# The third norm made inside the memory attention's output projection, its second half of columns block by block

**Profiler page.** One profiled execution on the slowest core, in us unless ns is written; L12 is line 12 of the kernel. 1 busy time (PEld: TensorE's weight loads), 2 busy tenths in 40 slices (PEclk: granted clock), 3 DMA queues, 4 the chain that ended last, 5 costly groups with the idle time before them and its releaser, 6 DMA issues.

```text
span 3645.3 us, 32317 instructions
## 1 busy us (share of the span) xinstructions
PE 2870.5 (79%) x8696; PEld 1444.5 (40%) x8696; DVE 2551.0 (70%) x5687; ACT 1504.9 (41%) x3973; POOL 1531.7 (42%) x1176
## 2 busy tenths in 40 slices
PE   7999998888987787777878888776666676666666
PEld 6777445776633333333323333222222222222222
DVE  4554444533577877888788777877787787778776
ACT  3221785423234444554344433433343344334342
POOL 0000110000155554555455555555555655565654
PEclk9999999998999899999999999888988888898988
DMA  2001002312599999999999999999999999999998
GB/s 110 18 18 47 1 1 111 115 50 78 198 418 419 418 418 410 404 416 418 414 411 418 412 411 408 414 408 417 419 401 420 418 411 420 412 414 410 415 413 349
DMA packets 177621, 1156.10 MB, mean 317 GB/s; under 512 B 19984, under 2 KB 22048, under 8 KB 46240
## 3 DMA queue, kind: packets, MB, share of 16 engines
q0 software_dynamic: 147456, 1073.81, 71.7%
q1 hardware_dynamic: 29984, 80.26, 6.1%
HBM read 1149.80 MB, written 4.19 MB: 317 GB/s over the span
## 4 chain that ended last, share of the span: by engine, by line
DMA 40%; PE 11%; ACT 8%; issue 7%; DVE 5%; POOL 2%; POOLq 0%; DVEq 0%; ACTq 0%
DMA early_rows<-in_uv,choice_index 21%; DMA rows<-in_uv,choice_index 18%; PE expert_acc L2636 10%; ACT L2512 2%; ACT L1802 2%; DVE expert_own_acc L2386 1%; POOL early_rows L1902 1%; DVE early_rows L2410 1%; ACT expert_wt L2514 1%; ACT expert_dg L2523 1%; DVE rows L2410 1%; ACT expert_wt L2512 1%; POOL rows L1902 1%; ACT choice_best L1802 1%; PE expert_side L2562 0%
## 5 line engine op out<-in xcount | busy, mean ns | idle before, releaser
L2636 PE MATMUL expert_acc<-early_rows,expert_dg 128*128 128x512 f32 x1756 | 954.3, 679 | 387.8 <-ACT expert_dg L2523 386.1
L1902 POOL DMA_INDIRECT early_rows<-in_uv,choice_index x586 | 850.3, 1451 | 744.1 <-PE expert_acc L2636 403.6
L2636 PE MATMUL expert_acc<-rows,expert_dg 128*128 128x512 f32 x1316 | 728.8, 690 | 287.7 <-ACT expert_dg L2523 286.8
L2410 DVE CUSTOM_DVE_ANT_0 early_rows<-early_rows,expert_xn 128x1024 f32<-128x1024 f32 x586 | 715.8, 1222 | 319.9 <-DMA early_rows<-in_uv,choice_index 316.1
L1902 POOL DMA_INDIRECT rows<-in_uv,choice_index x438 | 631.8, 1442 | 525.2 <-PE expert_acc L2636 300.0
L2512 ACT ACTIVATE expert_wt<-expert_dot 128x1 f32<-128x1 f32 x1024 | 207.5, 203 | 1479.4 <-DVE expert_dot L2410 1478.5
L2636 PEld LDWEIGHTS expert_acc<-early_rows,expert_dg 128*128 128x128 f32 x1756 | 346.5, 211 | 952.0 <-ACT expert_dg L2523 637.9
L2410 DVE CUSTOM_DVE_ANT_0 rows<-rows,expert_xn 128x1024 f32<-128x1024 f32 x438 | 535.4, 1222 | 234.7 <-DMA rows<-in_uv,choice_index 231.9
L2636 PEld LDWEIGHTS expert_acc<-rows,expert_dg 128*128 128x128 f32 x1316 | 264.8, 215 | 723.8 <-ACT expert_dg L2523 483.3
L2523 ACT ACTIVATE expert_dg<-ident,expert_wt 128x128 f32<-128x128 f32 x768 | 308.4, 402 | 25.1
L2514 ACT ACTIVATE expert_wt<-expert_wt,choice_gate 128x1 f32<-128x1 f32 x1024 | 301.3, 294 | 33.4
(11 more groups left out here) (369 smaller groups left out, 3937.7 us busy)
## 6 DMA issues: line engine op xcount, KB each, us to landing
early_rows<-in_uv,choice_index POOLq DMA_INDIRECT x586, 12.2
H<-in_x SPq DMA_DIRECT2D x8, 1024.0 KB, 10.2
pq_w_raw<-in_w_pq SPq DMA_DIRECT2D x16, 512.0 KB, 3.4
expert_w_raw<-in_w_pq SPq DMA_DIRECT2D x32, 256.0 KB, 9.4
rows<-in_uv,choice_index POOLq DMA_INDIRECT x438, 12.2
stick_w_raw<-in_w_feat SPq DMA_DIRECT2D x8, 512.0 KB, 3.3
tok_w_raw<-in_w_tok SPq DMA_DIRECT2D x8, 512.0 KB, 3.8
out_w_raw<-in_w_out SPq DMA_DIRECT2D x8, 512.0 KB, 3.9
```

The lines of the kernel that those rows point to most:

```text
L1902: pool.indirect_dma_start(out=self.rows[R % self.ROWS], out_offset=None, in_=uv, in_offset=bass.IndirectOffsetOnAxis(ap=index, axis=0), bo ...
L2410: nc.vector.tensor_tensor_reduce(rows[R % ROWS][:, 0:D], rows[R % ROWS][:, 0:D], xn[:, :], 1.0, 0.0, ALU.mult, ALU.add, dot[:, h % 2, r:r ...
L2636: last_mm = nc.tensor.matmul(acc[:, h * HALF:(h + 1) * HALF], dg[:, n % DG, :], rows[R % ROWS][:, D + h * HALF:D + (h + 1) * HALF], start= ...
```

**Timings so far.**

| what | value |
|---|---|
| median of 3 runs | 3648.94 us (3647.39 to 3649.08) |
| the profiled execution, its own time | 3647.04 us |
| span of its profile | 3645.3 us |
| PE busy | 2870.5 us (79%) |
| DVE busy | 2551.0 us (70%) |
| ACT busy | 1504.9 us (41%) |
| POOL busy | 1531.7 us (42%) |
| DMA queue 0 (the gathers) | 1073.81 MB, 71.7% of 16 engines' time |
| mean granted TensorE clock | 0.923 |

**Task.**

```python
h = h + mix @ w_out[i]
h = h + _mem_xattn(_rmsnorm(h, g_mem_q[i]), _rmsnorm(mem, g_mem_kv[i]), w_mq[i], w_mkv[i], w_mo[i])
h = h + _peer(_rmsnorm(h, g_ffn[i]), w_pq[i], sub_keys[i], peer_u[i], peer_v[i])   # PEER
return _rmsnorm(h, g_final)

def _rmsnorm(x, g):
    return x * lax.rsqrt(jnp.mean(x * x, axis=-1, keepdims=True) + EPS) * g

# _mem_xattn ends in:   return o @ w_o
# _peer: q = (xn @ w_pq) in 8 heads x 2 parts of 128; s = q . sub_keys; the top 16 of
# 128 x 128 pairs of keys; for each token and head, 16 rows of u and of v_emb are gathered:
#   w = softmax(best) * gelu(u[e] . xn);   out = sum of w * v_emb[e]
```

**Change tried.** A new phase `memory_out_phase` takes the place of the output projection's `token_gemm_phase` and of the third norm's `norm_phase`. It goes through pieces 0 to 3 as before, piece by piece; pieces 4 to 7 it goes through token block by token block, so all four are kept split at once (`split_slots=4`). When a block's second half is added to `H`, its squares, `rstd` (each block by itself, `per=1`), scale, gain, high and low parts are made on ScalarE and VectorE, and its transposes on TensorE: those of block b - 2 after the first piece of block b, those of blocks 2 and 3 after the last matmul. The normed block is written over the block of `y_t` that the projection has used. The first piece of `w_pq` is loaded and split within this phase. `BlocksNorm` can work by groups of blocks and use tiles that lie free; `w_mv`'s raw pieces and the second norm's tiles lie in such tiles too, and `scores` and `choice` move to the other side of SBUF. The squares' unused output goes to SBUF, where it was PSUM.

```diff
 class Weights:
     def highs(self, act, n, j):
         act.wait_ge(self.landed[j % self.R], self.turn(n, j))
-        if n >= 2:
-            act.wait_ge(self.used, self.per * (n + 1))
-        high(self.co.nc, self.hi[:, j % 2, :], self.raw[:, j % self.R, :]).then_inc(self.hi_ready, 1)
+        if n >= self.V:
+            act.wait_ge(self.used, self.per * (n + 3 - self.V))
+        high(self.co.nc, self.hi[:, j % self.V, :], self.raw[:, j % self.R, :]).then_inc(self.hi_ready, 1)
...
+def memory_out_phase(co, parts, nb, w, add, sums, gain, rstd, xs, full):
...
+        @block.tensor
+        def _(pe):
+            def piece(b, n):
+                for q in range(KP):
+                    k = KP * (n % U) + q
+                    last = product(nc, banks[b][:, :], [x[:, k, b * P:(b + 1) * P] for x in parts],
+                                   w.operand(n, slice(q * HALF, (q + 1) * HALF)), k == 0, k == KT - 1)
+                return last
+
+            pe.sem_inc(piece_done, 2 * nb)
+            for n in range(U):
+                pe.wait_ge(w.ready, n + 1)
+                for b in range(nb):
+                    piece(b, n).then_inc(piece_done, 1)
+            for b in range(nb):
+                pe.wait_ge(bank_free, b + 1)
+                for n in range(U, 2 * U):
+                    if b == 0:
+                        pe.wait_ge(w.ready, n + 1)
+                    last = piece(b, n)
+                    if n == U and b >= 2:
+                        norm.turn(pe, b - 2)
+                last.then_inc(piece_done, 1)
+            norm.turn(pe, nb - 2)
+            norm.turn(pe, nb - 1)
+
+        @block.scalar
+        def _(act):
+            act.preload_act_table_set(LN_EXP)
+            link = Chain(act, squared)
+            for n in range(w.pre, w.n):
+                w.highs(act, n, n % U)
+            for b in range(nb):
+                act.wait_ge(bank_free, nb + b + 1)
+                link(nc.scalar.activation(junk[:, :], tok(b), ACT.Square, accum_out=sums[:, b:b + 1]))
+                act.sem_inc(summed, 1)
+                norm.guess(act, b)
+                if b:
+                    norm.high(act, b - 1)
+                norm.scale(act, b)
+                if b == nb - 2:
+                    co.high_of_next(act)
+            norm.high(act, nb - 1)
+
+        @block.vector
+        def _(dve):
+            def empty(c, b):
+                dve.wait_ge(piece_done, 2 * nb + U * nb + (b + 1 if c else b + 1 - nb))
+                add(c, b, banks[b]).then_inc(bank_free, 1)
+
+            for n in range(w.pre, w.n - 1):
+                w.lows(dve, n, n % U)
+            empty(0, 0)
+            w.lows(dve, w.n - 1, (w.n - 1) % U)
+            for b in range(1, nb):
+                empty(0, b)
+            for b in range(nb):
+                empty(1, b)
+                dve.wait_ge(summed, b + 1)
+                norm.variance(dve, b)
+                if b:
+                    norm.take(dve, b - 1)
+                norm.refine(dve, b)
+                if b:
+                    norm.low(dve, b - 1)
+            co.low_of_next(dve)
+            norm.take(dve, nb - 1)
+            norm.low(dve, nb - 1)
+    co.end_phase()
...
-                w_mo = pieces("mo_w", KT, NB // 2, a['w_mo'], cx, raw_slots=2).ahead()
+                w_mo = pieces("mo_w", KT, NB // 2, a['w_mo'], cx, raw_slots=4, split_slots=4).ahead()
                 memory_attention_phase(co, q_a, NB // 2, k_t, v_m, by_block(y_t))
-                token_gemm_phase(co, "memout", by_tokens(y_t), NB // 2, w_mo, add,
-                                 squares=(lambda b: co.H[:, b, :], sums_f, 0, 0))
-        scores = co.sb("scores", [P, NB // 2, 2 * PH, NKEYS])
-        choice = Choice(co, ctx)
-        with ExitStack() as cx:
-            z_a = halves("z_a", HALF, cx)
-            w_pq = pieces("pq_w", 2 * PH, 1, a['w_pq'], cx, raw_slots=2).ahead()
-            norm_phase(co, "ffnnorm", lambda b: co.H[:, b, :], NB // 2, lambda b: gains[:, 3, :], by_block(z_a), rstd[:, 0:NB // 2], sums=sums_f)
+                w_pq.ahead()
+                memory_out_phase(co, y_t, NB // 2, w_mo, add, sums_f, gains[:, 3, :], rstd[:, 0:NB // 2],
+                                 q_a[:, 0:4, :].rearrange("p (s a) t -> p s (a t)", s=2),
+                                 q_a[:, 4:8, :].rearrange("p (s a) t -> p s (a t)", s=2).rearrange(
+                                     "p s (k t) -> p s k t", t=P))
+            scores = co.sb("scores", [P, NB // 2, 2 * PH, NKEYS], side="right")
+            choice = Choice(co, ctx)
             ring = Ring(co, ctx)
             gf = co.sb("gffn", [P, D], side="right")
-            key_scores_phase(co, z_a, w_pq, a['sub_keys'], scores, choice, ring, a['uv'], gf, a['g_ffn'])
+            key_scores_phase(co, y_t, w_pq, a['sub_keys'], scores, choice, ring, a['uv'], gf, a['g_ffn'])
```

More of the change, by code:

```diff
@@ L290, with __init__ @@
 class Weights:
-    def __init__(self, co, name, ctx, n, per, piece, raw_slots=4, U=4, side=None):
+    def __init__(self, co, name, ctx, n, per, piece, raw_slots=4, U=4, side=None, split_slots=2, raw=None):
         self.co, self.n, self.per, self.piece, self.R, self.U = co, n, per, piece, raw_slots, U
@@ L301, in __init__ @@
         self.hi_ready, self.ready, self.used = sem("hi_ready"), sem("ready"), sem("used")
-        self.raw = co.sb(f"{name}_raw", [P, raw_slots, KT * P], ctx=ctx, side=side)
-        self.hi = co.sb(f"{name}_hi", [P, 2, KT * P], F32R, ctx=ctx, side=side)
-        self.lo = co.sb(f"{name}_lo", [P, 2, KT * P], F32R, ctx=ctx, side=side)
+        self.V = split_slots
+        self.raw = co.sb(f"{name}_raw", [P, raw_slots, KT * P], ctx=ctx, side=side) if raw is None else raw
+        self.hi = co.sb(f"{name}_hi", [P, self.V, KT * P], F32R, ctx=ctx, side=side)
+        self.lo = co.sb(f"{name}_lo", [P, self.V, KT * P], F32R, ctx=ctx, side=side)
         self.fetched = False
@@ L351, in lows @@
         dve.wait_ge(self.hi_ready, n + 1)
-        low(self.co.nc, self.lo[:, j % 2, :], self.raw[:, j % self.R, :], self.hi[:, j % 2, :]).then_inc(self.ready, 1)
+        low(self.co.nc, self.lo[:, j % self.V, :], self.raw[:, j % self.R, :], self.hi[:, j % self.V, :]).then_inc(self.ready, 1)
     def operand(self, j, cols):
-        return self.hi[:, j % 2, cols], self.lo[:, j % 2, cols]
+        return self.hi[:, j % self.V, cols], self.lo[:, j % self.V, cols]
 def feature_gemm_phase(co, name, x, width, w, out):
@@ L699, with __init__ @@
 class BlocksNorm:
-    def __init__(self, co, name, cx, tok, nb, gain, place, sums, rstd, S):
+    def __init__(self, co, name, cx, tok, nb, gain, place, sums, rstd, S, per, xs=None, full=None):
         self.co, self.tok, self.nb, self.gain, self.place, self.S = co, tok, nb, gain, place, S
-        self.sums, self.rstd = sums, rstd
+        self.sums, self.rstd, self.per = sums, rstd, per
         (self.var_ready, self.logged, self.guess_ready, self.stepped, self.rstd_ready, self.scaled, self.turned, self.gained,
@@ L711, in __init__, with group, variance, guess @@
         self.var, self.tmp = (co.sb(f"{name}_{n}", [P, nb], ctx=cx) for n in ("var", "tmp"))
-        self.xs = co.sb(f"{name}_xs", [P, S, D], ctx=cx)
-        self.full = co.sb(f"{name}_full", [P, S, KT, P], ctx=cx)
+        self.xs = co.sb(f"{name}_xs", [P, S, D], ctx=cx) if xs is None else xs
+        self.full = co.sb(f"{name}_full", [P, S, KT, P], ctx=cx) if full is None else full
         self.pt = [cx.enter_context(co.nc.psum_tensor(f"{name}_pt{j}", [P, KT, P], F32)) for j in range(S)]
[L716 to L726, removed]
+    def group(self, g):
+        return slice(g * self.per, (g + 1) * self.per)
+    def variance(self, dve, g=0):
+        self.co.nc.vector.tensor_scalar(self.var[:, self.group(g)], self.sums[:, self.group(g)], 1.0 / D, EPS,
+                                        ALU.mult, ALU.add).then_inc(self.var_ready, 1)
+    def guess(self, act, g=0):
+        link = Chain(act, self.logged)
+        link.n = g
+        act.wait_ge(self.var_ready, g + 1)
+        link(self.co.nc.scalar.activation(self.tmp[:, self.group(g)], self.var[:, self.group(g)], ACT.Ln))
+        self.co.nc.scalar.activation(self.rstd[:, self.group(g)], self.tmp[:, self.group(g)], ACT.Exp,
+                                     scale=-0.5).then_inc(self.guess_ready, 1)
+    def refine(self, dve, g=0):
+        link = Chain(dve, self.stepped)
+        link.n = 8 * g
+        dve.wait_ge(self.guess_ready, g + 1)
+        of = self.group(g)
+        rstd_steps(link, self.co.nc, self.sums[:, of], self.var[:, of], self.tmp[:, of], self.rstd[:, of])
         dve.sem_inc(self.rstd_ready, 1)
     def scale(self, act, b):
-        act.wait_ge(self.rstd_ready, 1)
+        act.wait_ge(self.rstd_ready, b // self.per + 1)
         if b >= self.S:
@@ L775, in mixer_out_phase @@
         junk = cx.enter_context(nc.psum_tensor("mixout_junk", [P, D], F32))
```

(40 more changed lines are left out.)

**Effect.** Change in run time: -0.47%.

The kernel with the change took 3631.41 us (median of 5 runs, 3630.44 to 3634.10), the kernel before 3648.37 us (5 runs): a ratio of 0.9953, with a 95% interval of 0.9943 to 0.9964. That is 17.0 us, or 0.47%. The profiled execution's span fell from 3645.3 to 3629.6 us, by 15.7 us.

The account below looks back on a forecast made before the run. Latency, not an engine's work, was taken to bound the kernel where the change acts: a 12.9 us chain plus 1.8 us of moved transposes makes 22.7 become 14.7, 8.0 us saved, giving 3641 us, between 3636 and 3646.

Parts of the forecast that it names:

- The gap: Projection's last matmul to first key matmul: 22.7 us to become 14.7, counting 1.8 of transposes moved; 8.0 us saved.
- transposes moved into TensorE's stream: Two turns of 8 transposes move ahead of the projection's end, about 0.9 us each at full clock, 1.8 in all.
- The single terms: Last block's chain from last projection matmul to first key matmul, summed with small hand-overs to 12.9 us.
- from there to its scale: Last block, square's end to scale: 4.1 us before, put at 4.2 without border and table load but with another gain multiply.
- the phase border and the table load: Between last block's square and scale: the change removes both from the gap; the table load is 1.28 us.
- the other block's gain multiply: On VectorE between the last block's square and scale: another block's gain multiply comes in between, 1.2 us.
- The way to the other side: TensorE stalls in the projection's second half, works it off at low clock, gathers' rhythm worsens: 3657 us; slower given 0.03.
- a shift of the keys should shift the end by as much: Expert stage starts from the keys and keeps DMA queues about 99% busy, so the keys' shift passes to the end.

**Why the prediction was wrong, and where it was right.**

The time forecast was 3641 us, between 3636 and 3646; it was 3631.4. The kernel became 17.0 us faster, where 8.0 were forecast.

**The gap.** The forecast was that the 22.7 us between the projection's last and the keys' first matmul would come to 12.9 us, with 1.8 us of transposes moved into TensorE's stream ahead of it, 8.0 us saved in all. The gap measured 12.6 us, and the phase takes 47.0 us to its last matmul (802.07 to 849.1) where it took 45.2 (802.87 to 848.1), so 1.8 more. Gap and transposes make 8.3 us; the phase also began 0.8 us earlier in the profiled execution, and the key phase took 0.6 us more to the first gather, which came 8.5 us earlier. The saving of this step held, in part by luck, as the next paragraph shows.

**The single terms.** The forecast's gap was a sum of eight terms: to the end of the last block's square 2.1 us, from there to its scale 4.2, the scale 1.1, its turn (the transposes) 2.0, its gain multiply 1.2, high part 1.1, low part 1.2, and 0.8 to the first key matmul. They add up to 13.7 us and not to the 12.9 that were written, so by its own terms the step saved 7.2 us and not 8.0. The measured gap came near 12.9 by luck, because one term was mis-sized the other way. To the square's end 2.1 us were put and 2.1 measured; from there to the scale 4.2 put and 2.9 measured; from the scale to the gain multiply 3.1 put and 3.3 measured; from there to the first key matmul 4.3 put and 4.3 measured. In the second of these, the phase border and the table load had cost 1.7 us (from the square's last read, ended at 850.24, to the variance at 851.99; now 851.19 to 851.26), and the other block's gain multiply cost about 0.6 us instead of 1.2, since it runs beside the guess of `rstd` on ScalarE. The page "ScalarE activation tables: per-element evaluation and per-set limits" of the Trainium skill, section "What a function is on this engine", has a table load at 1283 ns; the trace before agrees, with 1.28 us.

**No stall in the new order.** The way to the other side, forecast at 3657 us, was that TensorE would wait within the second half of the projection, for splits of the weights or for scaled blocks. It did not: it was busy for 46.83 of 46.90 us.

**The step that failed: "a shift of the keys should shift the end by as much".** As a statement on the delay it is right: 8 unused squares put ahead of the keys in the changed kernel moved the first gather by 9.5 us and the time by 9.7 us (8.7 against the kernel before that ran beside each), and the same squares in the kernel before moved them by 6.6 and 6.8 us. It failed because it took the expert stage to be unchanged. The change also moves `scores` and `choice` to the other side of SBUF, and with them the addresses of all tiles that the expert stage allocates; the forecast put this at nothing and named no reason. **That placement is the main cause of what the forecast missed, and about half of the measured gain: with nothing but these two tiles moved, the kernel before took 3641.5 us against 3649.3, 7.8 us less (ratio 0.9977, 0.9967 to 0.9987).** The other half, 8.5 us at the first gather, is the gap. Together they make 16.3 us of the 17.0.

**How the placement acts.** The stage is bound by its gathers, 8192 packets of 8 KB on each of 16 DMA engines. With the old placement such a packet took 313.7 ns, with the new one 312.75 ns (means of the packets under 330 ns); 0.93 ns less in 8192 packets is 7.6 us, and 6.1 us if the 2% of longer packets are counted too. The packets land in seven row buffers in turn: four early ones on the right side of SBUF, and three late ones on the left, where the stage's other work tiles follow them. The traces show two parts.

- The packet's own address counts. In the three late row buffers the packets of 313 ns gave way to shorter ones: before, 1% of their packets took 311 ns and 42% took 313; after the change 25% and 9%. This is so in all five kernels in which the late buffers have a new address and in none of the three others, and it is not so for the four early buffers in any.
- Something beside it counts too. Shifting the stage's left tiles by 1344 bytes in the kernel before, with the early row buffers left where they were, took the packets of the early buffers from 313.76 to 313.07 ns (those of the late ones, which moved, from 313.57 to 312.15) and the kernel to 3639.3 us against 3647.8. With the same gap put further up, behind the work tile `hb`, so that no row buffer moved, the packets took 313.17 ns and the kernel 3644.9 us against 3651.0 (ratio 0.9984, 0.9975 to 0.9994). So another tile behind `hb` takes part: small vectors, weights, diagonals, accumulator or scratch.

Putting the four early buffers back in the changed kernel gave 3631.2 us, the time of the change: for them these two addresses made no difference.

**What stays open.** Which of the tiles behind `hb` it is, and by what path an address reaches the length of a packet, was not found. That shorter packets are why the stage is shorter was not shown apart from the placement: it is argued from the size and from eight kernels. Against it stands that the first 256 gathers took the same time before and after (694.2 and 693.9 us) though their packets were 1.0 ns shorter after, and that with all packets counted two kernels of different placement have the same mean (317.39 and 317.40 ns). The page "SBUF — State Buffer" of the Trainium skill, section "Terms", says that DMA and engine accesses to SBUF use separate ports and "physically cannot conflict". By that rule a shift of tiles that only engines touch would leave the packets as they are; no run here decides this, since the weight slots behind `hb` are themselves loaded by DMA. The page "DMA: Bandwidth & Descriptors" of the Trainium skill, section "How a descriptor splits into AXI transactions", has a transfer's cost depend on where its own bytes start against 256. The late buffers start 32 bytes past a multiple of 256 before the change and 96 after it; by the page's way of counting (an estimate) a packet would need 257 beats before and 259 after, and so become longer, where the traces show it shorter. The early ones start 224 bytes past such a multiple before the change and 32 after it, and putting them back changed the time by less than the spread of the runs.

**What to carry to other kernels.**

Where one stage fills most of a kernel and is bound by DMA, a change elsewhere that moves its tiles in SBUF can be worth as much as the change itself: here 0.2%, along with about 1 ns less in 313 ns per packet. So compare placements before claiming a gain of this size for an edit, and time the placement alone as a control. The work that a merged phase overlaps can be read off the last block's chain, as it was here to within 1.3 us in its worst term; a sum that ends there says nothing of a later stage whose tiles were moved.

**What the runs showed of the hardware that was not expected.**

- One unused tile of 1344 bytes per partition, put ahead of the left tiles, shortened the 8 KB gather packets into buffers that had not moved (mean 313.76 to 313.07 ns in the early buffers), those into the buffers that had moved by twice as much (313.57 to 312.15), and the kernel by 8.5 us.
- The histogram of packet durations differs in kind only for the buffers that moved: in the late ones 313 ns falls from 42% to 7% of the packets with this gap, and 311 ns, which 1% took before, rises to 22%. In the early ones 311 ns stays at 2% or less and 309 ns rises from 24% to 32%.
- Between the profiled executions the part ahead of the first gather differs by 1 to 2 us where the program up to there is the same: 942.83 in the kernel before, 941.12 and 941.42 in two kernels that differ from it only in addresses. It comes from the clock at which the output projection starts: between 802 and 812 us TensorE was granted 0.83 in the first and 1.00 in the other two, and 0.67 in two variants of the changed kernel whose projection then ended 1.6 and 1.7 us later than the change's. So a single trace bounds a term of that size no better than that.
